# Reordering the boundary between the up and the down projection of an MLP: product order, PSUM banks and the order of DMA loads

## Chip, core and metric

The kernel runs on one NeuronCore of a Trainium2 chip. The metric is the device time of one execution in microseconds (us); a comparison takes the median of several executions. The kernel is written at the level of engine instructions: every engine has its own list of instructions, semaphores tie the lists together, and what is issued first on an engine runs first.

## The reference, cut to what matters

The layer is one block of a decoder trunk on 1024 tokens of width 1024 in float32. Two attention parts and a cross attention come first. The change touches only the MLP and its seam:

```python
x = x + relu(RMSNorm(x) @ w_up)^2 @ w_down     # w_up 1024 x 4096, w_down 4096 x 1024
y = RMSNorm(x)
```

## The kernel before

**Split products.** Each float32 operand is kept as a high and a low part, and a product of two blocks is three matmuls: high*high, high*low, low*high. ScalarE (ACT) makes the high part by a copy with rounding, VectorE (DVE) the low part by a subtraction.

**Up projection.** The 4096 columns are cut into 16 quads (`QUADS`) of 256 columns. A quad is a 2x2 block product done with seven block products P1 to P7 and sums around them (a Strassen-Winograd scheme) instead of eight. One block product (`up_product`, L1306) is 12 matmuls of 128x128 weights against 512 tokens. `up_order` is the hand-written order of products on TensorE (PE); `up_dve_order` and `up_act_order` are the orders of the work around them on DVE and ACT. P1 and P2 share one bank (P2 is added onto P1 in PSUM, so it waits until ACT has copied P1 out, step `p1`), P6, P7 and P4 share one, P5 and P3 share one (`up_bank`). The DVE steps V, U3, C12, C22 and C21 (`tensor_op`, L2215) turn the banks into the four blocks A12, A11, A12, A11 and A21 of the activation in the tile `asq`; ACT applies relu and square. Steps `AS` make the sums S1 to S4 of the squared blocks in `a_f`; steps `Ahi` and `Alo` split blocks and sums into `a_hi` and `a_lo`. `a_f` and `a_lo` share their bytes, so the sums of a quad wait until the low sums of the quad before have been stored to DRAM (semaphore `op_stored["S"][1]`).

**Stores.** The GpSimd (POOL) queue stores `a_hi` and `a_lo` to the DRAM buffer `op_rows`, in the order A22, A1, S, high before low: 256, 256, 512, 512, 1024 and 1024 KB a quad. The last quad's stores are held back until later.

**Down projection.** Four groups of seven parts, 28 parts in all (`down_part`, L1383), each 48 matmuls. A part needs an activation operand, loaded from `op_rows` by `op_load` into one of three places `opA` (two DMAs of 1024 KB, high and low), and a weight operand `opB` made from quarters of `w_down` (B11, B21, B12, B22, 1024 KB each, `w_quarter`) or differences of them: ACT makes its high part (`op_hi_out`, L1667), DVE its low part (`op_lo_out`, L2154). Part 0 takes A11 and B11, part 1 takes A12 and B21, part 2 takes S1 and B12 - B11, part 3 takes S2 and a difference with B22. DVE adds each part's four banks into the residual tile X (`part_add`, L2185 and L2192). X was spilled to DRAM (`x_rows`) during the up projection, because its place held other operands, and comes back at the boundary.

**The seam.** All loads go through the SyncE (SP) queue, in program order: SP waits on a count of finished products, then issues. The order is B11 (after the last but one quad's P3), operand 0 high (after the last quad's P1), operand 0 low (after P2), the first halves of X tiles 4 to 7, B21, operand 1 (high and low), then after P7 B12, after all products operand 2, B22, the second halves of X tiles 4 to 7, whole rows of X tiles 0 to 3; then operand 3 as soon as part 0 is done. ACT makes opB 1 after its last `Ahi` step, DVE makes its low part after its last `Alo` step.

```python
            sp.wait_ge(up_done, up_count(QUADS - 1, "P2"))
            op_load(0, (1,))
            for t in range(4, TT):
                x_return(t, 0, 0)
            w_quarter("B21", B21, 0, 0, 0)
            op_load(1)
```

Of the kernel before, what the change touches and what calls it, by code (L numbers as in the profile page):

```python
# [33 lines left out]
T = 1024  # L34
# [3 lines left out]
HALF = 512  # L38
# [152 lines left out]
def up_order():  # L191

    steps = [("P1", 0), ("P2", 0), ("N", 7), ("P3", 0), ("P5", 0), ("P6", 0), ("P7", 0), ("P5", 1), ("P4", 0), ("P1", 1),
             ("P6", 1), ("P2", 1), ("P7", 1), ("P5", 2), ("P4", 1), ("P3", 1)]
    for q in range(2, QUADS):
        steps += [("P1", q), ("P6", q), ("P2", q), ("P7", q)]
        if q + 1 < QUADS:
            steps.append(("P5", q + 1))
        steps += [("P4", q), ("P3", q)]
    return steps  # L200


def up_dve_order():
# [9 lines left out]
    for q in range(2, QUADS):  # L213
        a, w = q - 1, q + 1
        more = w < QUADS
        steps += [("C12", a), ("AS", a, "S1"), ("AS", a, "S3"), ("AS", a, "S2"), ("AS", a, "S4"), ("Alo", a, "A22")]
        if more:
            steps.append(("Sum", w, "S1"))
        steps += [("Alo", a, "A1"), ("V", q)]
        if more:  # L220
            steps += [("Sum", w, "S2"), ("Wlo", w, "S1")]
        steps += [("Alo", a, "S"), ("U3", q), ("C22", q)]
        if more:
            steps += [("Sum", w, "S3"), ("Sum", w, "S4"), ("Wlo", w, "f1"), ("C21", q), ("Wlo", w, "f2"), ("Wlo", w, "S24")]
        else:
            steps += [("B", 0), ("C21", q)]
    a = QUADS - 1
    return steps + [("C12", a), ("AS", a, "S1"), ("AS", a, "S3"), ("AS", a, "S2"), ("AS", a, "S4"), ("Alo", a, "A22"),
                    ("Alo", a, "A1"), ("Alo", a, "S")]


def up_act_order():
# [7 lines left out]
    for q in range(2, QUADS):  # L240
        a, w = q - 1, q + 1
        more = w < QUADS
        steps += [("relu", a, "A12"), ("sq", a, "A12"), ("p1", q), ("Ahi", a, "A1")]
        if more:
            steps.append(("Whi", w, "S1"))
        steps += [("Ahi", a, "S"), ("Whi", w, "f1") if more else ("B", 0), ("relu", q, "A22"), ("sq", q, "A22"),
                  ("relu", q, "A11"), ("sq", q, "A11"), ("Ahi", q, "A22")]
        if more:
            steps += [("Whi", w, "f2"), ("Whi", w, "S24")]
        steps += [("relu", q, "A21"), ("sq", q, "A21")]  # L250
    a = QUADS - 1
    return steps + [("relu", a, "A12"), ("sq", a, "A12"), ("Ahi", a, "A1"), ("Ahi", a, "S")]


def up_count(q, name):

    return [ev for ev in up_order() if ev[0] != "N"].index((name, q)) + 1
# [8 lines left out]
def hybrid_layer(nc, x, mem, g_mix, w_in, b_forget, w_out, g_xattn, g_mem, w_xq, w_xk, w_xv, w_xo,  # L266
# [131 lines left out]
    with ExitStack() as ctx:  # L398
        def sem(name):
            return ctx.enter_context(nc.semaphore(name))  # L400
# [73 lines left out]
        x_spilled = [sem(f"x_spilled{i}") for i in range(TT // 2)]  # L474
        x_back = [sem(f"x_back{i}") for i in range(2)]
        t_sum = {name: sem(f"t_sum_{name}") for name in ("T1", "T2", "T4")}
# [215 lines left out]
        def _(sp):  # L692
# [218 lines left out]
        def _(pe):  # L911
# [387 lines left out]
            def up_product(q, name):  # L1299

                (wh, wl), (th, tl) = up_weight(q, name), up_right(name)
                opens = name in ("P1", "P5", "P6") or (name in ("P2", "P3") and not q)
                for k in range(4):
# [6 lines left out]
            for name, q in up_order():  # L1310
# [12 lines left out]
                elif name == "P2":  # L1323
                    if q:
                        pe.wait_ge(p1_out, q + 1)
                    else:
                        pe.wait_ge(tile_out, G_XO[1] + TT)
                    up_product(q, name)
                elif name == "P3":
                    pe.wait_ge(up_lo["S24"], q + 1)  # L1330
                    if q:
                        pe.wait_ge(c_made["A11"], q + 1)
                    else:
                        pe.wait_ge(late_lo, TT // 2)
                    up_product(q, name)
                elif name == "P4":
                    pe.wait_ge(up_lo["f2"], q + 1)
                    pe.wait_ge(u3_made, q + 1)
                    if not q:
# [27 lines left out]
            def down_part(n):  # L1367
# [3 lines left out]
                for s in range(4):  # L1371
                    if n >= 2:
                        pe.wait_ge(part_out, 4 * (n - 2) + s + 1)
                    elif n == 0 and s >= 2:
                        pe.wait_ge(c_made["A12"], QUADS + s - 2)
                    elif n == 1 and s == 0:
                        pe.wait_ge(a_relu["A22"], QUADS)
                    elif n == 1 and s == 2:
                        pe.wait_ge(c_made["A21"], QUADS)
# [12 lines left out]
        def _(act):  # L1392
# [276 lines left out]
            for kind, q, *name in up_act_order():  # L1669
# [21 lines left out]
                elif kind == "relu":  # L1691
                    if name == "A22" and q:
                        act.wait_ge(up_done, up_count(q, "P2"))
                        act.wait_ge(a_lo_done, ops_upto(q - 1, "A22"))
                        src = up_bank(q, "P2")
                    else:
                        act.wait_ge(c_made[name], q + (2 if name == "A12" else 1))
                        src = a_tile(name)
# [37 lines left out]
        def _(dve):  # L1736
# [439 lines left out]
            def part_add(n, s):  # L2176
# [3 lines left out]
                dve.wait_ge(part_done, 4 * n + s + 1)  # L2180
                if n in (0, 2) and s == 0:
                    dve.wait_ge(x_back[n // 2], (64, 128)[n // 2])
                if pos == 0:
# [33 lines left out]
            for kind, q, *name in up_dve_order():  # L2217
# [13 lines left out]
                elif kind == "C11":  # L2231
                    dve.wait_ge(p1_out, q + 1)
                    dve.wait_ge(up_done, up_count(q, "P2"))
                    tensor_op(a_tile("A22"), up_bank(q, "P2"), a_tile("A21"), ALU.add, c_made["A22"])
                elif kind == "V":
# [6 lines left out]
                elif kind == "C12":  # L2242
                    dve.wait_ge(v_made, q + 1)
                    if q:
                        dve.wait_ge(up_done, up_count(q, "P3"))
                    else:
                        dve.wait_ge(up_done, up_count(0, "P5"))
                    tensor_op(a_tile("A12"), up_bank(q, "P5"), a_tile("A12"), ALU.add, c_made["A12"])
                    if not q:
                        dve.wait_ge(c_made["A12"], 1)  # L2250
                        tensor_op(a_tile("A12"), up_bank(q, "P3"), a_tile("A12"), ALU.add, c_made["A12"])
# [3 lines left out]
                elif kind == "C22":  # L2255
                    dve.wait_ge(u3_made, q + 1)
                    tensor_op(a_tile("A11"), up_bank(q, "P5"), a_tile("A11"), ALU.add, c_made["A11"])
                elif kind == "C21":
                    dve.wait_ge(up_done, up_count(q, "P4"))
                    tensor_op(a_tile("A21"), up_bank(q, "P4"), a_tile("A21"), ALU.add, c_made["A21"])  # L2260
                elif kind == "AS":
# [95 lines left out]
```

## Time and profile before

| | us |
|---|---|
| median of 3 runs | 1613.56 |
| lowest, highest | 1612.50, 1614.55 |
| the profiled execution's own time | 1615.15 |
| its span, first to last instruction | 1613.4 |
| PE busy in the span | 1569.9 (97%) |
| DVE busy | 969.9 (60%) |
| ACT busy | 721.8 (45%) |

The span begins with the first and ends with the last instruction; 1.75 us of the profiled execution's own time lie outside it. The up projection's products end at about 1293 us of the span, the down projection's last matmul at 1605.8 us. Times in the rows below are microseconds from the span's start. In a row of PE, a start is exact, and the 0.39 us of one 128x512 matmul is its latency: in a dense stretch they start 0.227 us apart.

### The profile page before, as it was taken

What the parts mean: (1) busy time and instruction counts of PE and PEld (TensorE: products, weight loads), DVE (VectorE), ACT (ScalarE), POOL (GpSimd) and SP (SyncE); (2) the same over time, 40 slices, a digit from 0 to 9 for tenths busy, and PEclk for the clock granted to TensorE, in tenths of its full rate; (3) what the DMA queues carried; (4) which work ended last, traced back from release to release, by engine and by line L of the source; (5) the groups of instructions that cost most, each with busy time, mean ns of one, the idle gap of its engine ahead of it and who ended that gap; (6) DMA issues with size and microseconds to landing.
All of it is one profiled execution on the core that took longest, in us unless ns stands there. A gap on an engine that the chain in (4) does not pass through costs nothing.

```text
span 1613.4 us, 20975 instructions
## 1 busy us (share of the span) xinstructions
PE 1569.9 (97%) x8168; PEld 1333.4 (83%) x8168; DVE 969.9 (60%) x1583; ACT 721.8 (45%) x1154; POOL 65.1 (4%) x100
## 2 busy tenths in 40 slices
PE   6999999999999999999999998999999989999998
PEld 5888888888888788898888886788888878888886
DVE  6544444444444443663244568888888877576877
ACT  5645555455554651342132355566666631212113
POOL 0000000000000000000000000222222200000000
PEclk9999999999999899999999999999999999999999
DMA  5211110111100133052120041677777799776754
GB/s 189 56 27 29 28 27 16 27 29 29 27 17 26 39 127 109 27 156 78 39 66 1 30 140 48 245 236 237 253 253 253 272 393 360 280 285 227 255 196 157
DMA packets 153948, 213.32 MB, mean 132 GB/s; under 512 B 6480, under 2 KB 91600, under 8 KB 153840
## 3 DMA queue, kind: packets, MB, share of 16 engines
q1 hardware_dynamic: 137984, 153.34, 28.8%
q0 software_dynamic: 15872, 58.73, 9.9%
q8 instruction: 61, 1.00, 0.3%
q14 instruction: 31, 0.25, 0.0%
HBM read 144.80 MB, written 67.76 MB: 132 GB/s over the span
## 4 chain that ended last, share of the span: by engine, by line
PE 86%; DVE 5%; ACT 3%; SPq 2%; DMA 2%; issue 1%; DVEq 0%; ACTq 0%
PE psG L934 14%; PE psS L1383 8%; PE psO L1306 7%; PE psO L1127 7%; PE psG L1306 5%; PE psG L1383 5%; PE psO L1383 4%; PE psS L1306 4%; PE psG L916 4%; PE psG L917 4%; PE psG L918 4%; PE psS L1057 4%; PE psG L1033 3%; PE psS L946 2%; PE psS L945 2%; PE psG L1257 2%
## 5 line engine op out<-in xcount | busy, mean ns | idle before, releaser
L1127 PEld LDWEIGHTS psO<-V,pT 128*128 128x128 f32 x1152 | 147.8, 193 | 16.6 <-ACT pT L1501 6.6
L1501 ACT ACTIVATE pT<-psS 128x128 f32<-128x128 f32 (+7 forms) x128 | 80.1, 625 | 160.7 <-PE psS L1057 160.6
L1127 PE MATMUL psO<-V,pT 128*128 128x64 f32 x1152 | 145.4, 272 | 2.5 <-ACT pT L1501 2.4
L934 PE MATMUL psG<-act_hi,w_lo 128*128 128x512 f32 x344 | 144.1, 419 | 0.0
L934 PE MATMUL psG<-act_hi,w_hi 128*128 128x512 f32 x344 | 142.0, 413 | 0.0
L934 PE MATMUL psG<-act_lo,w_hi 128*128 128x512 f32 x344 | 139.1, 404 | 0.0
L1471 ACT ACTIVATE S<-S,row_max 128x128 f32<-128x128 f32 (+6 forms) x120 | 92.5, 771 | 70.6 <-DVE row_max L1870 70.6
L1870 DVE CUSTOM_DVE_ANT_1 S<-psS,X 128x256 f32<-128x256 f32 (+4 forms) x98 | 80.5, 821 | 59.5 <-PE psS L946 59.2
L1383 PE MATMUL psS<-opB_hi,act_hi 128*128 128x512 f32 x320 | 100.3, 389 | 2.2 <-DMA act_hi<-op_rows 2.2
L1738 DVE TENSOR_TENSOR w_lo<-raw,w_hi 128x1024 fp32r<-128x1024 f32 x61 | 74.5, 1222 | 38.2 <-ACT w_hi L1396 22.8
L1905 DVE TENSOR_SCALAR X<-psO,row_inv 128x64 f32<-128x64 f32 x128 | 36.3, 284 | 92.8 <-PE psO L1127 89.9
L1057 PE MATMUL psS<-ident,S 128*128 128x128 f32 x537 | 80.1, 276 | 1.8 <-ACT S L1471 1.6
L902 POOL DMA_DIRECT2D op_rows<-a_hi x48 | 32.5, 678 | 1121.4 <-ACT a_hi L1717 1059.2
L1482 ACT ACTIVATE w_hi<-raw 128x1024 fp32r<-128x1024 f32 x35 | 36.7, 1055 | 90.9 <-PE psG L918 72.6
L934 PEld LDWEIGHTS psG<-act_lo,w_hi 128*128 128x128 f32 x344 | 65.0, 189 | 9.8
L1383 PEld LDWEIGHTS psS<-opB_hi,act_hi 128*128 128x128 f32 x320 | 60.1, 188 | 15.1 <-DMA act_hi<-op_rows 2.6
L934 PEld LDWEIGHTS psG<-act_hi,w_lo 128*128 128x128 f32 x344 | 65.0, 189 | 8.5
L934 PEld LDWEIGHTS psG<-act_hi,w_hi 128*128 128x128 f32 x344 | 65.3, 190 | 7.8
L1057 PEld LDWEIGHTS psS<-ident,S 128*128 128x128 f32 x537 | 63.3, 142 | 8.1 <-ACT S L1471 3.4
L1699 ACT ACTIVATE asq<-asq 128x512 f32<-128x512 f32 x49 | 31.0, 633 | 84.7 <-DVE asq L2215 84.7
L945 PE MATMUL psS<-khh,qhl 128*128 128x512 f32 (+3 forms) x192 | 66.6, 347 | 0.2 <-DVE V L1824 0.2
L946 PE MATMUL psS<-klb,qb 68*128 68x512 f32 (+3 forms) x192 | 65.4, 352 | 0.0
(331 smaller groups left out, 3980.2 us busy)
## 6 DMA issues: line engine op xcount, KB each, us to landing
act_hi<-op_rows SPq DMA_DIRECT2D x38, 1024.0 KB, 7.6
act_lo<-op_rows SPq DMA_DIRECT2D x18, 1024.0 KB, 7.4
wf<-in_w_up_dram SPq DMA_DIRECT2D x32, 512.0 KB, 5.3
op_rows<-a_hi POOLq DMA_DIRECT2D x16, 1024.0 KB, 6.5
op_rows<-a_lo POOLq DMA_DIRECT2D x16, 1024.0 KB, 7.8
raw<-in_w_in_dram SPq DMA_DIRECT2D x22, 512.0 KB, 4.0
op_rows<-a_hi POOLq DMA_DIRECT2D x16, 512.0 KB, 3.4
op_rows<-a_lo POOLq DMA_DIRECT2D x16, 512.0 KB, 4.3
```

Of the source, the lines that this page charges most:

```text
L916: nc.tensor.matmul(dst, sh, mh, start=(k == 0), stop=False)
L934: mm = nc.tensor.matmul(dst, a, b, start=(r == 0), stop=(r == 23))
L945: nc.tensor.matmul(dst, qhl[par][h][:, rows_q], khh[par][h][:, keys], start=True, stop=False)
L946: mm = nc.tensor.matmul(dst, qb_[par][h][:, rows_q], klb[par][h][:, keys], start=False, stop=True)
L1057: mm = nc.tensor.transpose(psS[u % 2][:, b * P:(b + 1) * P], S_of(which, u)[:, b * P:(b + 1) * P], ident[:])
L1127: mm = nc.tensor.matmul(psO[:, u % 2, 0:HEAD], pT[:, b * P:(b + 1) * P], V[par][:, b, h * HEAD:(h + 1) * HEAD], start=(b == 0), stop=(b == ...
L1306: mm = nc.tensor.matmul(up_bank(q, name), a[:, cs], b[:, k, :], start=(opens and k == 0 and r == 0), stop=(k == 3 and r == 2), skip_group_ ...
L1383: mm = nc.tensor.matmul(part_bank(n, s), a_op[a][:, k, tok], b_op[b][:, k, :], start=(k == 0 and r == 0), stop=(k == 3 and r == 2))
L1471: nc.scalar.activation(S_of(which, u), S_of(which, u), ACT.Exp, bias=row_max[:, u % 2:u % 2 + 1], scale=-1.0, accum_out=row_sum[:, u % 2:u ...
L1501: nc.scalar.activation(pT[:, first:n], psS[u % 2][:, first:n], ACT.Copy).then_inc(pT_done, 1)
L1738: nc.vector.tensor_tensor(dst, src, hi.bitcast(f32), ALU.subtract).then_inc(sem_, 1)
L1870: nc.vector.tensor_tensor_reduce(out=blocks(S_of(which, u)), in0=blocks(psS[u % 2][:, 0:n * P]), in1=rows, scale=-1.0, scalar=3.0e38, op0= ...
```

## The change

The last quad (15) is treated apart. Its P1 runs ahead of quad 14's P3, and its products then run in the order P2, P6, P3, P7, P4. Its P2 and P4 take one half of the bank pair `psS[1]` and its P3 the other, so each opens a sum of its own and no longer adds onto an earlier product; DVE makes the additions instead (a new step C11, a second addition in C12, C21 from U3). C22 now follows C21. On SP, operand 0 high goes first, then B11, operand 0 low and the whole of operand 1, and only then X's first halves and B21; operand 2 no longer waits for the last product. X comes back in three parts: the first halves of tiles 0 to 3 go behind operand 3, and DVE waits for them at part 5. The core of the diff:

```diff
-    for q in range(2, QUADS):
-        steps += [("P1", q), ("P6", q), ("P2", q), ("P7", q)]
...
+    for q in range(2, QUADS - 1):
+        steps += [("P1", q), ("P6", q), ("P2", q), ("P7", q), ("P5", q + 1), ("P4", q)]
+        if q + 2 < QUADS:
+            steps.append(("P3", q))
+    q = QUADS - 1
+    return steps + [("P1", q), ("P3", q - 1), ("P2", q), ("P6", q), ("P3", q), ("P7", q), ("P4", q)]
...                                                                    # up_dve_order
+    q = QUADS - 1
+    a = q - 1
+    return steps + [("AS", a, "S1"), ("AS", a, "S3"), ("AS", a, "S2"), ("C12", a), ("AS", a, "S4"), ("Alo", a, "A22"),
+                    ("Alo", a, "A1"), ("V", q), ("C11", q), ("Alo", a, "S"), ("C12", q), ("U3", q), ("B", 0), ("C21", q), ("C22", q),
+                    ("AS", q, "S1"), ("AS", q, "S3"), ("AS", q, "S2"), ("AS", q, "S4"), ("Alo", q, "A22"), ("Alo", q, "A1"),
+                    ("Alo", q, "S")]
...                                                                    # up_act_order
+    return steps + [("p1", q), ("relu", a, "A12"), ("sq", a, "A12"), ("Ahi", a, "A1"), ("Ahi", a, "S"), ("relu", q, "A22"),
+                    ("sq", q, "A22"), ("Ahi", q, "A22"), ("B", 0), ("relu", q, "A12"), ("sq", q, "A12"), ("relu", q, "A21"),
+                    ("sq", q, "A21"), ("relu", q, "A11"), ("sq", q, "A11"), ("Ahi", q, "A1"), ("Ahi", q, "S")]
...                                                                    # up_bank
+            if q == QUADS - 1 and name in ("P2", "P3", "P4"):
+                half = int(name == "P3")
+                return psS[1][:, half * HALF:(half + 1) * HALF]
...                                                                    # part_bank
-            low = (psS[1][:, 0:HALF], psS[1][:, HALF:T], psS[0][:, 0:HALF], psS[0][:, HALF:T])
+            low = (psS[0][:, 0:HALF], psS[0][:, HALF:T], psS[1][:, HALF:T], psS[1][:, 0:HALF])
...                                                                    # SP
+            sp.wait_ge(up_done, up_count(QUADS - 1, "P1"))
+            op_load(0, (0,))
             sp.wait_ge(up_done, up_count(QUADS - 2, "P3"))
             w_quarter("B11", B11, 0, 1, 0)
-            sp.wait_ge(up_done, up_count(QUADS - 1, "P1"))
-            op_load(0, (0,))
             sp.wait_ge(up_done, up_count(QUADS - 1, "P2"))
             op_load(0, (1,))
+            op_load(1)
+            sp.wait_ge(up_done, up_count(QUADS - 1, "P6"))
             for t in range(4, TT):
                 x_return(t, 0, 0)
             w_quarter("B21", B21, 0, 0, 0)
-            op_load(1)
             sp.wait_ge(up_done, up_count(QUADS - 1, "P7"))
             w_quarter("B12", B12, 0, 1, 1)
-            sp.wait_ge(up_done, UP_PRODUCTS)
             op_load(2)
             w_quarter("B22", B22, 0, 0, 1)
             for t in range(4, TT):
                 x_return(t, 1, 1)
+            sp.wait_ge(up_done, UP_PRODUCTS)
             for t in range(4):
-                sp.dma_start(X[:, t, :], x_rows[t]).then_inc(x_back[1], 16)
+                x_return(t, 1, 1)
             for n in range(N_PARTS - 3):
                 g, pos = divmod(n, 7)
                 sp.wait_ge(part_done, 4 * (n + 1))
                 op_load(n + 3)
+                if n == 0:
+                    for t in range(4):
+                        x_return(t, 0, 2)
...                                                                    # PE, P4 and down_part
+                    if q < QUADS - 1:
+                        pe.wait_ge(u3_made, q + 1)
+                    else:
+                        pe.wait_ge(c_made["A22"], 2)
...
+                    elif n == 0:
+                        pe.wait_ge(c_made["A12"], (QUADS, QUADS + 1, QUADS + 2, QUADS + 2)[s])
+                        if s == 1:
+                            pe.wait_ge(c_made["A11"], QUADS)
+                        elif s == 3:
+                            pe.wait_ge(c_made["A21"], QUADS)
...                                                                    # DVE, part_add and C12
+                if n in (0, 2, 5) and s == 0:
+                    i = (0, 2, 5).index(n)
+                    dve.wait_ge(x_back[i], (64, 128, 64)[i])
...
+                    apart = q in (0, QUADS - 1)
+                    dve.wait_ge(up_done, up_count(q, "P5" if apart else "P3"))
+                    tensor_op(a_tile("A12"), up_bank(q, "P5"), a_tile("A12"), ALU.add, c_made["A12"])
+                    if apart:
+                        dve.wait_ge(c_made["A12"], 1 if not q else q + 2)
                         dve.wait_ge(up_done, up_count(q, "P3"))
```

## Rows read from the trace of the kernel before

**Rows 1.** The page: busy us of each engine, share of the span, instructions.

```profile
PE 1569.9 (97%) x8168; PEld 1333.4 (83%) x8168; DVE 969.9 (60%) x1583; ACT 721.8 (45%) x1154; POOL 65.1 (4%) x100
```

**Rows 2.** Waits of PE from 1280 to 1345: total us, times, longest.

```profile
PE psS L1383 <- DMA act_hi<-op_rows: 2.2, 1, 2.2
PE psG L1383 <- DMA act_hi<-op_rows: 2.1, 1, 2.1
PE psG L1383 <- DMA act_lo<-op_rows: 1.0, 1, 1.0
PE psO L1306 <- DVE asq L2215: 0.9, 1, 0.9
```

**Rows 3.** The chain that ended last: start us, us, what, instructions.

```profile
1273.18 2.72 PE psS L1306 x12
...
1315.55 16.26 DMA act_hi<-op_rows
...
1331.85 7.36 PE psG L1383 x24
...
1344.65 10.88 PE psS L1383 x48
...
1600.33 5.45 PE psO L1383 x24
```

**Rows 4.** Windows: busy us of PE, PEld, DVE, ACT, POOL; PE clock, DMA share, GB/s.

```profile
1274.00:1278.00 4.00, 4.00 (x19) 3.31 (x18) 4.00 (x6) 2.36 (x4) 0.00 (x0) 1.00 0.29 16
1278.00:1302.20 24.20, 21.15 (x92) 16.93 (x91) 15.24 (x17) 13.47 (x16) 3.50 (x5) 1.00 1.03 389
1302.20:1331.80 29.60, 26.56 (x116) 21.32 (x114) 23.62 (x23) 9.92 (x9) 0.00 (x0) 1.00 1.05 391
1331.90:1339.20 7.30, 7.30 (x25) 5.85 (x26) 4.91 (x4) 0.00 (x0) 0.00 (x0) 0.77 1.05 387
...
550.60:564.20 13.60, 12.25 (x52) 10.83 (x49) 7.39 (x17) 8.69 (x18) 0.00 (x0) 0.50 0.20 58
```

**Rows 5.** SP's issues in order of time: start us, us, what, DMAs.

```profile
1275.93 0.37 SPq L841 DMA_DIRECT2D qB<-in_w_down_dram  x1
...
1284.09 0.37 SPq L837 DMA_DIRECT2D act_hi<-op_rows  x1
1284.83 6.33 SPq L845 DMA_DIRECT2D X<-x_rows  x4
1291.20 1.33 SPq L841 DMA_DIRECT2D qB<-in_w_down_dram  x1
```

**Rows 6.** DMA issues: KB each, median us to landing (B21; operand 1; S low store).

```profile
qB<-in_w_down_dram SPq DMA_DIRECT2D x1, 1024.0 KB, 11.0
...
act_lo<-op_rows SPq DMA_DIRECT2D x1, 1024.0 KB, 12.3
...
op_rows<-a_lo POOLq DMA_DIRECT2D x1, 1024.0 KB, 12.9
```

**Rows 7.** Timeline of PE, ACT, DVE and POOL around parts 0 and 1.

```profile
1284.78 0.75 POOL L902 DMA_DIRECT2D op_rows<-a_lo  x1 [1.54 <-DVE a_lo L1738]
...
1295.52 0.50 PE L1383 MATMUL psS<-opB_hi,act_hi 128*128 128x512 f32 x1 [2.17 <-DMA act_hi<-op_rows]
...
1297.81 1.29 DVE L2215 TENSOR_TENSOR a_f<-asq 128x512 f32<-128x512 f32 x2 [3.66 <-DMA op_rows<-a_lo]
...
1302.42 1.90 ACT L1667 ACTIVATE opB_hi<-qB 128x2048 fp32r<-128x2048 f32 x1
...
1304.76 2.28 DVE L2154 TENSOR_TENSOR opB_lo<-qB,opB_hi 128x2048 fp32r<-128x2048 f32 x1
...
1307.66 0.50 PE L1383 MATMUL psG<-opB_hi,act_lo 128*128 128x512 f32 x1 [0.96 <-DMA act_lo<-op_rows]
```

**Rows 8.** Timeline of DVE: C12 of quad 14; U3 of quad 15.

```profile
1276.09 0.69 DVE L2215 TENSOR_TENSOR asq<-psS,asq 128x512 f32<-128x512 f32 x1
...
1286.82 0.69 DVE L2215 TENSOR_TENSOR asq<-psO,asq 128x512 f32<-128x512 f32 x1 [2.33 <-PE psO L1306]
```

More of the change, by code:

```diff
@@ L212, in up_dve_order @@
              ("Wlo", 2, "S24")]
-    for q in range(2, QUADS):
+    for q in range(2, QUADS - 1):
         a, w = q - 1, q + 1
[L215 to L229, printed above, removed]
+        steps += [("C12", a), ("AS", a, "S1"), ("AS", a, "S3"), ("AS", a, "S2"), ("AS", a, "S4"), ("Alo", a, "A22"),
+                  ("Sum", w, "S1"), ("Alo", a, "A1"), ("V", q), ("Sum", w, "S2"), ("Wlo", w, "S1"), ("Alo", a, "S"), ("U3", q),
+                  ("C22", q), ("Sum", w, "S3"), ("Sum", w, "S4"), ("Wlo", w, "f1"), ("C21", q), ("Wlo", w, "f2"),
+                  ("Wlo", w, "S24")]
+    q = QUADS - 1
[4 more added lines that the diff above has]
+                    ("Alo", q, "S")]
 def up_act_order():
@@ L239, in up_act_order @@
              ("relu", 1, "A21"), ("sq", 1, "A21")]
-    for q in range(2, QUADS):
+    for q in range(2, QUADS - 1):
         a, w = q - 1, q + 1
[L242 to L252, printed above, removed]
+        steps += [("relu", a, "A12"), ("sq", a, "A12"), ("p1", q), ("Ahi", a, "A1"), ("Whi", w, "S1"), ("Ahi", a, "S"),
+                  ("Whi", w, "f1"), ("relu", q, "A22"), ("sq", q, "A22"), ("relu", q, "A11"), ("sq", q, "A11"), ("Ahi", q, "A22"),
+                  ("Whi", w, "f2"), ("Whi", w, "S24"), ("relu", q, "A21"), ("sq", q, "A21")]
+    q = QUADS - 1
+    a = q - 1
+    return steps + [("p1", q), ("relu", a, "A12"), ("sq", a, "A12"), ("Ahi", a, "A1"), ("Ahi", a, "S"), ("relu", q, "A22"),
+                    ("sq", q, "A22"), ("Ahi", q, "A22"), ("B", 0), ("relu", q, "A12"), ("sq", q, "A12"), ("relu", q, "A21"),
+                    ("sq", q, "A21"), ("relu", q, "A11"), ("sq", q, "A11"), ("Ahi", q, "A1"), ("Ahi", q, "S")]
 def up_count(q, name):
@@ L474, in hybrid_layer @@
         x_spilled = [sem(f"x_spilled{i}") for i in range(TT // 2)]
-        x_back = [sem(f"x_back{i}") for i in range(2)]
+        x_back = [sem(f"x_back{i}") for i in range(3)]
         t_sum = {name: sem(f"t_sum_{name}") for name in ("T1", "T2", "T4")}
@@ L1301, in up_product @@
                 (wh, wl), (th, tl) = up_weight(q, name), up_right(name)
-                opens = name in ("P1", "P5", "P6") or (name in ("P2", "P3") and not q)
+                opens = name in ("P1", "P5", "P6") or (name in ("P2", "P3", "P4") and q in (0, QUADS - 1) and (q, name) != (0, "P4"))
                 for k in range(4):
@@ L1323, in _ @@
                 elif name == "P2":
-                    if q:
+                    if not q:
+                        pe.wait_ge(tile_out, G_XO[1] + TT)
+                    elif q < QUADS - 1:
                         pe.wait_ge(p1_out, q + 1)
-                    else:
-                        pe.wait_ge(tile_out, G_XO[1] + TT)
                     up_product(q, name)
@@ L1330, in _ @@
                     pe.wait_ge(up_lo["S24"], q + 1)
-                    if q:
+                    if not q:
+                        pe.wait_ge(late_lo, TT // 2)
+                    elif q < QUADS - 1:
                         pe.wait_ge(c_made["A11"], q + 1)
-                    else:
-                        pe.wait_ge(late_lo, TT // 2)
                     up_product(q, name)
@@ L1373, in down_part @@
                         pe.wait_ge(part_out, 4 * (n - 2) + s + 1)
-                    elif n == 0 and s >= 2:
-                        pe.wait_ge(c_made["A12"], QUADS + s - 2)
+                    elif n == 0:
[4 more added lines that the diff above has]
+                            pe.wait_ge(c_made["A21"], QUADS)
                     elif n == 1 and s == 0:
                         pe.wait_ge(a_relu["A22"], QUADS)
+                        pe.wait_ge(p1_out, QUADS)
                     elif n == 1 and s == 2:
@@ L1691, in _ @@
                 elif kind == "relu":
-                    if name == "A22" and q:
+                    if name == "A22" and q in (0, QUADS - 1):
+                        act.wait_ge(c_made["A22"], 1 if not q else 2)
+                        src = a_tile(name)
+                    elif name == "A22":
                         act.wait_ge(up_done, up_count(q, "P2"))
@@ L1696, in _ @@
                     else:
-                        act.wait_ge(c_made[name], q + (2 if name == "A12" else 1))
+                        act.wait_ge(c_made[name], q + (1 if name != "A12" else 2 if q < QUADS - 1 else 3))
                         src = a_tile(name)
@@ L2233, in _ @@
                     dve.wait_ge(up_done, up_count(q, "P2"))
+                    if q:
+                        dve.wait_ge(a_sum, 4 * q)
+                        dve.wait_ge(a_lo_done, ops_upto(q - 1, "A22"))
                     tensor_op(a_tile("A22"), up_bank(q, "P2"), a_tile("A21"), ALU.add, c_made["A22"])
@@ L2256, in _ @@
                     dve.wait_ge(u3_made, q + 1)
+                    if q == QUADS - 1:
+                        dve.wait_ge(c_made["A21"], QUADS)
                     tensor_op(a_tile("A11"), up_bank(q, "P5"), a_tile("A11"), ALU.add, c_made["A11"])
@@ L2259, in _ @@
                     dve.wait_ge(up_done, up_count(q, "P4"))
-                    tensor_op(a_tile("A21"), up_bank(q, "P4"), a_tile("A21"), ALU.add, c_made["A21"])
+                    if q == QUADS - 1:
+                        dve.wait_ge(u3_made, QUADS)
+                    tensor_op(a_tile("A21"), up_bank(q, "P4"), a_tile("A11" if q == QUADS - 1 else "A21"), ALU.add, c_made["A21"])
                 elif kind == "AS":
```

13 lines of the change are left out of this document (removed).

## The prediction, written before the changed kernel was run

> **What bounds the kernel now.** The page comes first: PE is busy for 97% of the span [rows 1], so only places where PE stands still or runs slowly can give time back. The waits of PE around the seam come second [rows 2]: four idle spells, 0.9 us before the last quad's P4, 2.2 us before part 0, 1.0 us before part 1, 2.1 us before part 3, 6.2 us in all. Three of the four end with a DMA. Third, the chain [rows 3]: after part 3 it is PE alone, from 1344.65 to the end of the row at 1600.33, 5.45 us long, which is 1605.78. That is 261.1 us for the 24 parts that are left, 10.88 us each, the 48-matmul length that the row at 1344.65 shows. Nothing is to be had behind part 3. Before it, the row at 1331.85 has 7.36 us for 24 matmuls that cost 5.44 us elsewhere: PE had come out of its wait at the lower clock (mean grant 0.77 [rows 4]), which cost 1.92 us. So the whole prize at this seam is 6.2 + 1.9 = 8.1 us, 0.5% of the time.
>
> The fourth view decides what part of it can be had: the windows [rows 4]. From 1274 to 1278 the DMA engines move 16 GB/s. From 1278 to 1331.8 they move 389 to 391 GB/s at a busy share of 1.03 to 1.05, without a break. The loads of the seam stand in one line behind each other, and 1 MiB (1.0486 MB) takes 1.0486/0.389 = 2.70 us of it. The landings show the line: B21, issued at 1291.20, lands 11.0 us later at 1302.2; the first half of operand 1, issued behind it at 1292.58, lands 12.3 us later at 1304.9, one 2.7 us step on [rows 5 to 7]. Whoever moves ahead in this line pushes another back.
>
> **The change part by part.** *PE's order.* Quad 14's P3 stood at 1273.18 [rows 3]. From there the new order has seven products of 2.72 us, P1, P3(14), P2, P6, P3, P7, P4: end at 1292.2. Before, PE began its wait for part 0 at 1295.52 - 2.17 = 1293.35 [rows 7]: 1.1 us gained. P4's wait for U3 is gone, since P4 now needs only C11. DVE sets part 0's start: U3 after P7 (end 1289.5), 0.69 us, then 2.28 us for part 0's low weight operand [rows 7, 8]: 1292.6 instead of 1295.52. Part 0 would then end at 1292.6 + 10.88 = 1303.5. All this is worth something only if part 1 can begin then.
>
> *SP's order.* Part 1 needs operand 1 and B21. Before, 3 MiB of loads (B11, operand 0) and 1 MiB of X stood ahead of B21, and operand 1 behind it. Now operand 1's 2 MiB stand ahead of X and B21. The line starts no sooner: the first load is still released by the product that ends before 1275.93 [rows 5], and the engines are full from 1278 on in either order. So operand 1 comes some 5.4 us sooner and B21 later by 2 x 2.70 = 5.4 us, at 1307.6. Behind B21 come ACT's high part and DVE's low part. Before, B21 landed at 1302.2, ACT began at 1302.42, took 1.90 us, and DVE's 2.28 us began at 1304.76 [rows 7], some 0.4 us later than ACT's end, since DVE was finishing a low part of its own. That is 0.22 + 1.90 + 0.1 + 2.28 = 4.5 us from landing to operand: part 1 can begin at 1307.6 + 4.5 = 1312.1, against 1307.66. PE idles 8.6 us ahead of it, and what part 0 gained is lost with it. The stall of operand 1's low half, 1.0 us, is gone; what is late next is B21.
>
> *DVE's and ACT's order.* The second way to part 1's operand goes through the stores. The sums of quad 15 wait for quad 14's last low store: issued at 1284.78, landed 12.9 us later, DVE released at 1297.81, and from there 1304.76 + 2.28 - 1297.81 = 9.23 us to part 1's low operand [rows 6, 7]. Now C12(14) comes one product later (1278.8 against 1276.09 [rows 8]), and V and C11 stand ahead of that low part: its store goes out some 3.2 us later, at 1288.0. If its landing moves by 3 to 4 us, to about 1301 or 1302, the operand is there at 1310 to 1311, just under the 1312.1 above. Lower bound: nothing else on the engines, 3.25 MiB of stores, no earlier than 1295. Upper: stores and loads share the engines evenly, 3.25 x 2 x 2.70 = 17.5 us from about 1286, that is 1303.5 and a landing up to 1305, operand at 1314. I keep 1312.1.
>
> *Smaller edits.* One addition more in C11, one more in C12, 0.69 us each, and relu from SBUF: they lie in DVE's waits (2.33 us before U3 [rows 8], 3.66 us before the sums [rows 7]); without that cover they are 1.4 us on part 0's start, inside 8.6 us of slack. Part 0's second bank now waits for C22, behind C21: 1292.6 + 2 x 0.69 = 1294.0, needed at 1295.3. X's first halves of tiles 0 to 3, 1 MiB, no longer stand ahead of operand 3: that lands at 1331.85 - 2.7 = 1329.1, needed after parts 1 and 2, at 1312.1 + 21.8 = 1333.9. So the wait before part 3 goes, but nothing is gained from it. Those halves themselves land one or two steps later, by 1334.5, and DVE asks for them at part 5, past 1355. SP's new wait for P6 (done at 1284.1) holds back X, B21 and B12, but the line ahead of them is some 3 MiB long by then, so it costs nothing. X's first halves of tiles 4 to 7, just ahead of B21, land at about 1305, before DVE gets to them.
>
> *The clock.* After 2.13 us of idle PE ran at the lower clock and lost 1.92 us; after 2.17 us before part 0 it did not [rows 2 to 4]. An idle spell four times as long I charge with the 1.92 us of the nearest row. Bounds: nothing, as after part 0's wait, and 6.8 us, half of the longest low stretch of the trace, 13.6 us at grant 0.50 [rows 4].
>
> The Trainium skill, page "TensorE: Matmul & The Clock Gate", section "HAM oscillation — how this bites in real kernels", says that a wait for a DMA between two bursts of matmuls sends PE back to half clock and the next burst starts slow. By that rule the 1.92 us are due; by the row of part 0's wait alone they would be 0 and the sum 0.1 us.
>
> *The sum.* Part 3 ends at 1312.1 + 3 x 10.88 + 1.92 = 1346.7 against 1344.65: 2.0 us later, and everything behind it is the same 261.1 us. Own time of the execution: 1615.15 + 2.0 = 1617.2. The profiled execution stands 1.59 us above the median of the runs, so the median becomes 1613.56 + 2.0 = **1615.6 us**, 0.12% slower. A measurement of this kernel tells about 0.2%, 3.2 us, from no change: no difference. Own range: with no clock loss 1613.7; with the operand at 1314 and 1.92 us, 1617.5.
>
> **The rivals.** *Slower: the stores, or the clock, cost more.* The load ring is now full when quad 14's stores start, and before it held less: B11 and operand 0's first half were out, the second half was issued only at 1284.09 [rows 5]. If the last low store lands at 1304 or later, the operand comes at 1313.3 or later and the store decides; from 1304.1 on the sum passes 3.2 us. At 1306 it is 5.2 us, 1618.8. A low clock that lasts 3 us longer adds 1.5 us: 3.5 us, 1617.1. Against it: the B21 path hides the first 1302.9 - 1297.7 = 5.2 us of the store's delay.
>
> *Faster: B21 is not held up.* If loads issued later overtake earlier ones, or the engines had room, B21 lands by about 1299 and part 1 can start at 1303.5. Then parts 0 to 2 run through to 1325.3 and operand 3 ends the last wait at 1329.1: part 3 ends at 1340.0 without, 1341.9 with the clock loss, 4.7 or 2.7 us sooner, 1608.9 to 1610.8. It decides from a part 1 start before 1308.8 (no clock loss). For it: B21's issue need not move much, and X and B21 are released by products that end 1.1 us sooner. Against it: landings in issue order [rows 5 to 7], and the store path, which before gave 1307.0 and now starts 3.2 us later.
>
> The Trainium skill, page "DMA: Bandwidth & Descriptors", section "Queues, rings and completion order", states that completion is not first in, first out per issuing engine. By that rule B21 could overtake; the landings above, one 2.7 us step apart, do not show it.
>
> *No effect as described.* P4's wait or another one on PE keeps the products until 1294: part 1 still starts at 1312.1, time as forecast.
>
> **How the numbers follow.** Forecast with its variants inside 0.2% (the last rival too): 0.52. Slower by more: 0.36, of it the stores 0.22, the clock 0.14. Faster by more: 0.12. The range leaves out the faster rival, 1608.9 to 1610.8, and the far end of the slower one: 1612.0 (B21 1.7 us sooner than reckoned, no clock loss) to 1619.2 (store at 1306, 0.4 us more of clock loss).
>
> **What would show it.** Right: PE without a break from 1273 to 1292, part 0 starting near 1292.6; one idle spell of 8 to 9 us before part 1, ended by DVE's low part of B21; B21 landing near 1307.6; no wait before part 3; a low grant just behind part 1's start. Wrong: B21 landing by 1303; DMA share falling under 1 between 1278 and 1307; the sums of quad 15 released after 1304, which would put the stores in B21's place; or new waits behind part 3.

## The result, and the profile after

The changed kernel takes 1616.97 us (median of 20 runs, 1615.50 to 1617.98), the kernel before 1614.06 us in the runs beside it (20 runs, 1612.50 to 1616.49): a ratio of 1.0017 with an interval of 1.0011 to 1.0023. It is 2.9 us slower, where the prediction said 2.0 us slower. That is under the 0.2% (3.2 us) that the prediction took for no difference, but the interval leaves out 1, so the loss is small and real. The profiled execution's own time is 1617.95 us, its span 1615.8 us. In the rows below line numbers have moved: the matmul of a down part is L1390, of an up product L1305, DVE's operand low part L2164, ACT's high part L1674, `tensor_op` L2226, `op_load` L832, `w_quarter` L836, `x_return` L840.

The page's line of busy times hardly moves against [rows 1] (PE 0.6 us more), so most of the loss is idle time of PE:

```profile
PE 1570.5 (97%) x8168; PEld 1335.0 (83%) x8168; DVE 970.7 (60%) x1585; ACT 721.8 (45%) x1154; POOL 65.1 (4%) x100
```

Waits of PE from 1270 to 1350 (total us, times, longest). The four waits of [rows 2] have become one long one:

```profile
PE psG L1390 <- issue: 7.6, 1, 7.6
PE psS L1390 <- issue: 0.3, 1, 0.3
```

The chain of waits (start us, us, what). PE runs without a break from 1273.79 to 1292.83, part 0 begins at 1293.14, then PE stands for 7.57 us, and the first half of part 1 takes 7.74 us instead of 5.44. Part 3 ends at 1346.79, against 1344.65 in [rows 3]; behind it the 24 parts take the same 261.1 us (1602.47 + 5.45 - 1346.79).

```profile
1273.79 2.72 PE psG L1305 x12
1276.51 5.44 PE psS L1305 x24
...
1293.14 11.14 PE psS L1390 x48
1304.29 7.57 issue
1311.86 7.74 PE psG L1390 x24
...
1346.79 10.88 PE psS L1390 x48
...
1602.47 5.45 PE psO L1390 x24
```

Windows (us, busy us of PE, PEld, DVE, ACT, POOL, then clock, DMA share, GB/s). The DMA engines are nearly as full as in [rows 4] (379 GB/s up to 1302.2, where it was 389). The granted clock is 1.00 when PE stops at 1304, falls while it stands, and is 0.50, the 1.2 GHz level, when part 1 starts:

```profile
1278.00:1302.20 24.20, 23.89 (x106) 19.50 (x105) 12.68 (x14) 13.06 (x16) 3.48 (x5) 1.00 1.00 379
1302.20:1308.00 5.80, 2.09 (x10) 1.39 (x8) 5.06 (x7) 2.68 (x2) 0.00 (x0) 1.00 1.05 395
...
1308.00:1310.00 2.00, 0.00 (x0) 0.00 (x0) 2.00 (x2) 2.00 (x4) 0.00 (x0) 0.83 1.05 387
1312.00:1314.00 2.00, 2.00 (x5) 1.61 (x6) 2.00 (x2) 0.00 (x0) 0.00 (x0) 0.50 1.06 390
```

SP's issues in order of time (start us, us, what, DMAs): operand 1 is now issued at 1282.72, ahead of X and B21, where [rows 5] had it last.

```profile
1282.72 0.92 SPq L832 DMA_DIRECT2D act_lo<-op_rows  x2
1284.70 5.76 SPq L840 DMA_DIRECT2D X<-x_rows  x4
1290.51 1.63 SPq L836 DMA_DIRECT2D qB<-in_w_down_dram  x1
```

Landings (KB each, median us from issue): B21 takes 16.5 us where [rows 6] has 11.0, and lands at 1290.51 + 16.5 = 1307.0. Quad 14's last low store, issued at 1288.55, takes 13.9 us against 12.9.

```profile
qB<-in_w_down_dram SPq DMA_DIRECT2D x1, 1024.0 KB, 16.5
...
op_rows<-a_lo POOLq DMA_DIRECT2D x1, 1024.0 KB, 13.9
```

Timelines of ACT and DVE behind these two landings (start us, us, engine, what; in brackets the idle time before and what ended it). The sums of quad 15 start at 1302.54, 4.7 us later than in [rows 7], B21's high part at 1307.14, its low part at 1309.47. That one ends at 1311.75; PE starts at 1311.86. The profile names no releaser for PE here ("issue"), but the end of `opB_lo` stands right before it.

```profile
1307.14 1.89 ACT L1674 ACTIVATE opB_hi<-qB 128x2048 fp32r<-128x2048 f32 x1
...
1302.54 1.29 DVE L2226 TENSOR_TENSOR a_f<-asq 128x512 f32<-128x512 f32 x2 [8.10 <-DMA op_rows<-a_lo]
...
1307.27 2.29 DVE L1748 TENSOR_TENSOR a_lo<-a_f,a_hi 128x2048 fp32r<-128x2048 f32 x1 [0.30 <-ACT a_hi L1727]
1309.47 2.28 DVE L2164 TENSOR_TENSOR opB_lo<-qB,opB_hi 128x2048 fp32r<-128x2048 f32 x1
```

So two ways reach part 1's low operand almost together. By B21 alone it would be there at 1307.0 + 0.14 + 1.89 + 0.1 + 2.28 = 1311.4; by the store, the sums and the low parts that DVE's list puts first, at 1302.54 + 9.21 = 1311.75, the same length as the 9.23 us of [rows 7]. (The 0.14 us is not a delay behind the landing alone, since ACT ends its step before at that moment, 1305.32 + 1.91 us. But two runs below in which B21 alone decides have 4.4 us from its landing to part 1, which gives the same 1311.4.) The experiments have to part these two, and the clock.

### The profile page after: what moved, and what is told of

It is laid out like the page before. It is cut to its first block, busy times and chain, and to the rows that moved or that the text cites. A ratio compares the mean times of both kernels' runs of the same rounds, so it can differ in the third digit from the quotient of the medians.

```text
span 1615.8 us, 20988 instructions
## 1 busy us (share of the span) xinstructions
PE 1570.5 (97%) x8168; PEld 1335.0 (83%) x8168; DVE 970.7 (60%) x1585; ACT 721.8 (45%) x1154; POOL 65.1 (4%) x100
## 3 DMA queue, kind: packets, MB, share of 16 engines
q1 hardware_dynamic: 138560, 153.34, 28.7%
## 4 chain that ended last, share of the span: by engine, by line
PE 89%; DVE 5%; ACT 3%; issue 2%; DMA 1%; SPq 0%; DVEq 0%; ACTq 0%
PE psG L933 14%; PE psS L1390 9%; PE psO L1305 7%; PE psO L1126 7%; PE psS L1305 5%; PE psG L1390 5%; PE psG L1305 5%; PE psO L1390 5%; PE psG L915 4%; PE psG L916 4%; PE psG L917 4%; PE psS L1056 4%; PE psG L1032 3%; PE psS L945 2%; PE psS L944 2%
## 5 line engine op out<-in xcount | busy, mean ns | idle before, releaser
L1390 PE MATMUL psS<-opB_hi,act_hi 128*128 128x512 f32 x320 | 100.2, 389 | 0.3 <-issue 0.3
L1390 PEld LDWEIGHTS psS<-opB_hi,act_hi 128*128 128x128 f32 x320 | 60.1, 188 | 13.1 <-issue 0.7
```

Source lines behind the costliest of these rows:

```text
L1390: mm = nc.tensor.matmul(part_bank(n, s), a_op[a][:, k, tok], b_op[b][:, k, :], start=(k == 0 and r == 0), stop=(k == 3 and r == 2))
```

## The experiments

The seam begins anywhere from 1274.1 to 1276.8 us of a span, so the table counts from the seam's own start, the issue of its first load on SP (1275.93 before [rows 5], 1276.55 after). Each entry is a start or landing read from the one trace of that run, less this start; a landing is an issue plus the time to land. The ratios are medians of 7 to 20 runs.

| kernel | sums released | B21 landed | part 1 starts | part 4 starts | ratio to before (interval) |
|---|---|---|---|---|---|
| before | 21.9 | 26.3 | 31.7 | 68.7 | 1 |
| changed | 26.0 | 30.5 | 35.3 | 70.2 | 1.0017 (1.0011 to 1.0023) |
| SP order undone | 24.3 | 25.9 | 33.6 | 69.0 | 1.0000 (0.9991 to 1.0009) |
| weights before low sums | 25.4 | 30.7 | 35.1 | 69.8 | 1.0019 (1.0010 to 1.0028) |
| both | 24.1 | 25.9 | 31.3 | 65.8 | 0.9989 (0.9980 to 0.9998) |
| PE kept busy | 26.2 | 30.5 | 35.5 | 68.4 | 1.0007 (0.9998 to 1.0016) |
| only operand 1 ahead | 20.7 | 31.3 | 35.7 | 70.2 | 1.0014 (1.0005 to 1.0023) |
| X whole ahead of operand 3 | 25.3 | 31.3 | 35.7 | 70.9 | 1.0018 (1.0008 to 1.0027) |
| B21 first | 24.3 | 20.9 | 29.3 | 64.1 | 0.9983 (0.9974 to 0.9992) |
| operand 3 ahead of X | 23.5 | 20.7 | 28.5 | 63.6 | 0.9981 (0.9972 to 0.9990) |
| operand 4 ahead of X | 23.7 | 20.9 | 28.7 | 62.1 | 0.9973 (0.9962 to 0.9984) |

**SP's order undone**, the rest of the change kept:

```diff
             op_load(0, (1,))
-            op_load(1)
             sp.wait_ge(up_done, up_count(QUADS - 1, "P6"))
...
             w_quarter("B21", B21, 0, 0, 0)
+            op_load(1)
```

> The changed kernel, with X's first halves and B21 again ahead of operand 1 on SP. Theory (B21 and the store of the last low sums hold part 1 back equally long): B21 lands some 5 us sooner, near 1301.5, but the sums of quad 15 are still released near 1302.5 and part 1 still starts near 1311.8; no change against the changed kernel, ratio to the kernel before 1.0015 to 1.002. Rival (B21's place alone, as the prediction's sum had it): part 1 starts at operand 1's landing, near 1307.5, part 3 ends 4.3 us sooner, ratio 0.999.

1613.89 us, ratio 1.0000: neither of the two expectations. In the medians the whole loss is gone, so SP's order is what costs. In the trace B21 lands 4.6 us sooner than in the changed kernel, but part 1 starts only 1.7 us sooner, by just what the sums are released sooner. They are released sooner because the store that they wait for lands in 12.1 us instead of 13.9:

```profile
op_rows<-a_lo POOLq DMA_DIRECT2D x1, 1024.0 KB, 12.1
```

By the loads alone, which the prediction has as the cause, part 1 could have started when operand 1's low half landed, at 1306.23 or 31.3 us of the seam (B21's operand would be there at 25.9 + 4.5 = 30.4); it came at 33.6. DVE's timeline of this run shows that B21's low part waits for nothing but its place in DVE's list, 6.95 us behind the sums:

```profile
1299.18 1.29 DVE L2226 TENSOR_TENSOR a_f<-asq 128x512 f32<-128x512 f32 x2 [6.36 <-DMA op_rows<-a_lo]
...
1303.92 2.29 DVE L1748 TENSOR_TENSOR a_lo<-a_f,a_hi 128x2048 fp32r<-128x2048 f32 x1 [0.30 <-ACT a_hi L1727]
1306.13 2.29 DVE L2164 TENSOR_TENSOR opB_lo<-qB,opB_hi 128x2048 fp32r<-128x2048 f32 x1
```

From the sums' start to part 1 it is 9.3 us here and 9.3 us in the changed kernel: the store's path decides here, by 2.3 us over the loads.

**Part 1's weights made before the low sums**, SP's order as changed. ACT's and DVE's steps for opB 1 move ahead (and out of the loop over parts):

```diff
-                    ("AS", q, "S1"), ("AS", q, "S3"), ("AS", q, "S2"), ("AS", q, "S4"), ("Alo", q, "A22"), ("Alo", q, "A1"),
+                    ("AS", q, "S1"), ("AS", q, "S3"), ("AS", q, "S2"), ("AS", q, "S4"), ("B", 1), ("Alo", q, "A22"), ("Alo", q, "A1"),
...
-                    ("sq", q, "A21"), ("relu", q, "A11"), ("sq", q, "A11"), ("Ahi", q, "A1"), ("Ahi", q, "S")]
+                    ("sq", q, "A21"), ("relu", q, "A11"), ("sq", q, "A11"), ("Ahi", q, "A1"), ("B", 1), ("Ahi", q, "S")]
...
-                if n + 1 < N_PARTS:
+                if 0 < n < N_PARTS - 1:
```

> The changed kernel with its SP order, but on DVE part 1's low weight operand stands right behind the sums of quad 15 and ahead of their low parts, and on ACT its high part stands ahead of the high part of the sums. Theory (two ways tie): the operand still waits for B21, landed near 1307.0, and is ready near 1311.5; part 1 starts within 0.5 us of the changed kernel's 1311.86, ratio to the kernel before 1.0015 to 1.002. Rival (the store path alone): the operand is ready near 1307.5, part 1 starts 4 us sooner, ratio 0.999.

1617.31 us, ratio 1.0019. With the low sums out of the way PE still stands for 7.3 us, as expected; DVE itself now waits, 4.65 us for ACT's high part of B21, with B21 landing at 1305.45 and part 1 starting 4.4 us behind it, at 1309.85:

```profile
1307.45 2.29 DVE L2164 TENSOR_TENSOR opB_lo<-qB,opB_hi 128x2048 fp32r<-128x2048 f32 x1 [4.65 <-ACT opB_hi L1674]
```

**Both** edits together:

> Both edits of the two runs before: X and B21 ahead of operand 1, and part 1's weight operand ahead of the low sums. Theory (two ways tie): only now does part 1 start sooner, at 1307.5 to 1308, set by operand 1's landing; PE's idle spell shrinks from 7.6 to about 3.5 us, the ratio to the kernel before is 0.999 to 1.000. Rival (something else holds part 1, for example operand 1's activation half or the banks): part 1 stays near 1311.8, ratio 1.0017.

1611.70 us, ratio 0.9989. Only with both ways shortened does part 1 start 4.0 us sooner; then operand 1's own low half ends the wait, 3.5 us, as the chain shows:

```profile
1287.67 17.67 DMA act_lo<-op_rows
1305.34 0.04 issue
1305.38 7.33 PE psG L1390 x24
```

**PE kept busy** through the idle time: 30 more matmuls ahead of part 1, whose result part 1 overwrites, nothing else changed (the three waits ahead of them are left out below).

```diff
+                if n == 1:
...
+                    for _ in range(30):
+                        nc.tensor.matmul(psG[0][:], a_hi[:, 2, 0:P], a_hi[:, 2, :], start=True, stop=True)
```

> The changed kernel with 30 additional matmuls of 128x512 on PE between part 0 and part 1, into part 1's first bank, which part 1 then opens anew; they fill 6.8 of the 7.6 us in which PE idles. Theory: the idle spell costs more than its length, since PE comes out of it at the lower clock: 24 matmuls took 7.74 us instead of 5.44. With PE kept busy the grant stays at 1.00 and part 3 ends 2.3 us sooner; ratio to the kernel before 1.0002 to 1.0006. Rival (the lower clock comes from elsewhere, or the additional matmuls run into part 1): the 24 matmuls still take over 7 us or part 1 starts later, ratio 1.0017 or more.

1615.40 us, ratio 1.0007. Part 1 starts as late as before the edit, but runs at the full clock, 5.73 us for the first 24 matmuls instead of 7.74. That prices the clock loss at 2.0 us in the trace and at 1.6 us in the medians (1.0017 less 1.0007, a little more left than expected; the two intervals overlap slightly):

```profile
1303.57 6.80 PE psG L1400 x30
1310.37 0.93 issue
1311.30 5.73 PE psG L1390 x24
```

**Only operand 1 ahead**, on the kernel before: one line of its SP list moved, nothing else of the change.

```diff
             op_load(0, (1,))
+            op_load(1)
             for t in range(4, TT):
                 x_return(t, 0, 0)
             w_quarter("B21", B21, 0, 0, 0)
-            op_load(1)
```

> The kernel before with one edit alone: operand 1 ahead of X's first halves and B21 on SP. Theory (B21's place in the line is enough): B21 lands 5 us later than before, at about 30.5 us behind the release of the first load of the seam (the end of quad 15's P1), part 1 starts at about 35 us behind it instead of 31.7, PE idles 6 to 8 us there although no product has moved; ratio to the kernel before 1.0005 to 1.0015. Rival (the new order of products and of DVE's steps, by its later store, is what costs): part 1 starts within 1 us of before, ratio 0.9995 to 1.0005.

1616.20 us, ratio 1.0014. This one line gives B21's delay, the late part 1 and the slow half of it. PE's idle spell is 3.1 us, not the 6 to 8 that I expected, since part 0 ends later here. The sums are released at 20.7 us, 15 us ahead of part 1, so here B21's landing alone sets it (31.3 + 4.4 = 35.7). Part 0, too, ran partly at the low clock, 12.70 us for its 48 matmuls, behind a 2.5 us wait:

```profile
1295.12 12.70 PE psS L1383 x48
1307.82 3.07 issue
1310.89 7.33 PE psG L1383 x24
```

**X whole ahead of operand 3**, as in the kernel before:

```diff
             for t in range(4):
                 x_return(t, 1, 1)
+                x_return(t, 0, 2)
...
-                if n == 0:
-                    for t in range(4):
-                        x_return(t, 0, 2)
```

> The changed kernel with the first halves of X tiles 0 to 3 again ahead of operand 3. Theory (the prediction's): operand 3 lands 2.7 us later, still before part 3 needs it, since parts 1 and 2 end late; no wait before part 3, part 3 ends where it does in the changed kernel, ratio to the kernel before 1.0012 to 1.0022. Rival (the third part of X's return is worth its 2.7 us): a wait before part 3 appears and the ratio is 1.003.

1617.43 us, ratio 1.0018, and no wait before part 3: the return of X in three parts is worth nothing while part 1 is late. In this trace the two ways to part 1 end in the other order: B21 lands at 31.3 us, and DVE, done with the low sums, waits 1.00 us for its high part. So which of the two is last differs from run to run:

```profile
1309.17 2.29 DVE L2162 TENSOR_TENSOR opB_lo<-qB,opB_hi 128x2048 fp32r<-128x2048 f32 x1 [1.00 <-ACT opB_hi L1672]
```

**B21 first**, then operand 1, then X, with part 1's weights made before the low sums as above:

```diff
-            op_load(1)
             sp.wait_ge(up_done, up_count(QUADS - 1, "P6"))
+            w_quarter("B21", B21, 0, 0, 0)
+            op_load(1)
             for t in range(4, TT):
                 x_return(t, 0, 0)
-            w_quarter("B21", B21, 0, 0, 0)
```

> The changed kernel with B21 first, then operand 1, then X's first halves on SP, and part 1's weight operand ahead of the low sums on DVE and ACT. Theory (the line of loads and the store path are all that held the gain back): part 1 starts near 29 us behind the release of the first load, PE idles about 1.5 us there and keeps its full clock, operand 3 (landing near 52) then ends one more wait of about 1.5 us, part 3 ends near 63.3 us instead of 68.7 before; ratio 0.9962 to 0.9972. Rival (another load or DVE's work for part 2 takes the place of the wait): part 1 starts as early, but a wait of 3 us or more shows before part 2 or 3, ratio 0.998 to 0.9995.

1611.45 us, ratio 0.9983: faster than before, though by less than I expected. The ratio is in the rival's range, but the rival's wait of 3 us or more is not there. Part 1 starts 6.0 us sooner than in the changed kernel, at the full clock, and the next things that are late show among PE's waits: operand 1's low half, and operand 3 before part 3.

```profile
PE psG L1390 <- DMA act_lo<-op_rows: 1.6, 1, 1.6
PE psG L1390 <- DMA act_hi<-op_rows: 1.2, 1, 1.2
```

The profiled span, 1607.7 us, is 1.4 us below the mean span of the eleven runs, 1609.1, so this trace flatters the kernel.

**Operand 3 ahead of X's late halves**, on top of that:

```diff
-            for t in range(4, TT):
-                x_return(t, 1, 1)
-            sp.wait_ge(up_done, UP_PRODUCTS)
-            for t in range(4):
-                x_return(t, 1, 1)
...
                 if n == 0:
+                    for t in (4, 5, 6, 7, 0, 1, 2, 3):
+                        x_return(t, 1, 1)
```

> The kernel of the run before this one (B21 first, weight operand ahead of the low sums), with operand 3 also ahead of X's second halves. Theory: operand 3 lands some 5 us sooner, the wait before part 3 goes, part 3 ends near 61.9 us behind the release of the first load; DVE waits for X's second halves before part 2's sums until about 52, which PE feels only at part 4, 10 us later; ratio 0.9952 to 0.9965. Rival (DVE's delayed sums reach PE): a wait before part 4 eats the gain, ratio as in the run before this one or above.

1611.23 us, ratio 0.9981, no better, as the rival had it but not by its cause: the wait before part 3 is gone, and one before part 4 has taken its place, for operand 4, which now stands behind 3 MiB of X:

```profile
PE psS L1387 <- DMA act_lo<-op_rows: 1.8, 1, 1.8
```

DVE waits 4.24 us for X ahead of part 2's sums in this run; none of PE's waits is put down to it.

**Operand 4 ahead of X's first halves** as well:

```diff
+                if n == 1:
                     for t in range(4):
                         x_return(t, 0, 2)
```

> The kernel of the last run (B21 first, weight operand ahead of the low sums, operand 3 ahead of X's second halves), with X's first halves of tiles 0 to 3 behind operand 4 instead of ahead of it. Theory (the line of loads is what is left): operand 4 lands 2.7 us sooner, the 1.8 us wait before part 4 goes, ratio to the kernel before 0.9965 to 0.9980. Rival (DVE's sums, late by their wait for X, hold part 4 as well): the wait before part 4 stays over 1 us, ratio as in the last run, 0.998.

1609.01 us (7 runs, 1608.62 to 1609.31) against 1613.13 us, ratio 0.9973: it beats both kernels. Against the run before it (0.9981) the intervals overlap; the trace has part 4 1.5 us sooner. What PE still waits for from 1290 to 1600 is this:

```profile
PE psG L1388 <- DMA act_lo<-op_rows: 0.9, 1, 0.9
PE psS L1388 <- issue: 0.5, 2, 0.3
```

**The same kernels again**: before twice, changed once, unaltered, to see how much of a single trace is that execution's own.

> The kernel before once more, for its profile alone: from the release of the first load of the seam to the end of part 3 it had 68.7 us, of which 1.9 us the lower clock at part 3. Theory (whether a wait of 2 us costs the clock differs from execution to execution): the same waits, but low grants at another place or at none, 67 to 70 us. Rival (the low grant belongs to the wait): again 68.7 us with the low grant at part 3 alone.

> The kernel before a third time, as in the run before this one, with the same two expectations.

> The changed kernel once more, for its profile alone: 70.2 us from the release of the first load of the seam to the end of part 3, 7.6 us of idle before part 1, 2.3 us of clock loss behind it. Theory: a wait this long always brings the lower clock, so the same within 0.7 us. Rival (the clock is as changeable here as before): 68.0 to 68.5 us with full grant at part 1.

1612.83, 1613.78 and 1618.30 us. Counted from the seam's start, part 4 starts at 67.5 and 68.3 us in the kernel before and at 70.4 in the changed one; the changed kernel's trace repeats itself (idle 7.75 us, then 7.67 us for 24 matmuls). The sums were released at 20.4 and 20.1 us in these traces of the kernel before, where the first had 21.9, and at 26.2 in the changed one. In the kernel before the low clock wanders. The first trace has it in part 3 [rows 4]; in the second it comes in part 0, behind a wait of 3.0 us, as two windows of that run show, and part 3 runs at full clock behind a wait of 1.4 us; the third has it in part 3 again, behind 2.0 us, and keeps the full clock in part 0 behind 2.7 us. The last line is the first half of part 3 in the second trace.

```profile
1296.00:1298.00 2.00, 2.00 (x7) 1.55 (x6) 1.90 (x4) 0.01 (x1) 0.00 (x0) 0.65 1.05 399
1298.00:1300.00 2.00, 2.00 (x6) 1.57 (x5) 1.70 (x3) 1.90 (x1) 0.00 (x0) 0.50 1.05 399
...
1331.14 5.75 PE psG L1383 x24
```

## Why the prediction was right

The likeliest case came about, by its own steps but for one, the store's path. This execution reaches quad 14's P3, or what now has its slot, 0.61 us later than [rows 3] (1273.79 against 1273.18); that much is taken off below.

- **PE's order.** Products end at 1292.2 and part 0 starts at 1292.5; said were 1292.2 and 1292.6. P4's wait is gone. As said, nothing came of it: with operand 1 behind B21 again the new orders give 1.0000.
- **SP's order.** B21 lands at 1306.4, said 1307.6, and by itself would set part 1 back to 1310.8; part 1 starts at 1311.2, said 1312.1. PE idles 7.6 us, said 8.6. Counted from the seam's start B21 is 4.2 us later, not 5.4. That SP's order is the cause of the loss is shown from both sides: the new products without it give 1.0000, and the one-line edit of the kernel before, which makes B21 5.0 us late, gives 1.0014 of the 1.0017. Putting B21 first makes part 1 early.
- **DVE's and ACT's order.** This term was mis-sized. I had the store release the sums 3 to 4 us later and its path end 1 to 2 us under B21's. Between the two traces compared it was 4.1 us (26.0 against 21.9): 3.2 us from the later issue, as reckoned, and the rest from a landing that took 13.9 instead of 12.9 us. Against the mean of all three traces of the kernel before (20.8), the mean of the two of the changed one (26.1) is 5.3 us later. What the sum left out is that SP's order delays the store too: its landing took 13.2 to 14.0 us in the five traces with operand 1 ahead of B21 and the new products, and 11.4 to 12.2 us in the five with the new products and operand 1 behind B21; why is not shown. The two ways came out 0.3 us apart, the store's last. So B21's place is not the only way by which SP's order acts: undoing that order gave back 1.7 us at part 1 in the trace, not 4.6, and the better version needs both edits.
- **The clock.** I charged 1.92 us; the first half of part 1 lost 7.74 - 5.44 = 2.30 us, and the filler matmuls gave 2.0 us of it back. The other 0.3 us is not clock: behind an idle spell 24 matmuls take 5.73 to 5.75 us at the full clock too, and the 1.92 us, read off 7.36 us in the same way, hold such a 0.3 us as well. The kernel before has one low stretch in each of its three traces, in part 3 or in part 0, so between the two kernels the clock differs by some tenths only. The Trainium skill, page "TensorE: Matmul & The Clock Gate", section "HAM oscillation — how this bites in real kernels", says that a wait for a DMA between bursts, if it is long enough, sends PE back to half clock; the waits of 7.57 and 7.75 us agree. The short waits of the kernel before follow no rule that these traces show: the clock fell behind 2.1, 2.0 and 3.0 us, and stayed up behind 1.4, 2.2 and 2.7 us.
- **Smaller edits.** Additions, X's third part and operand 3 were put at nothing. The whole X ahead of operand 3 again gave 1.0018 for 1.0017.
- **The sum.** Part 3 ends at 1346.2, said 1346.7; that it comes so close is in part luck, since part 1 started 0.9 us sooner than said and the clock took 0.4 us more. The median named, 1615.6 us, starts from 1613.56; in 20 runs the kernel before has 1614.06, which is 0.5 of the 1.4 us that are missing to 1616.97. What the sum lacked lies elsewhere: the time outside the span was 1.73 to 1.91 us in each of the runs of the kernel before that were compared, and 2.10 to 2.24 us in the 20 of the changed kernel, 0.37 us more on average. With it the 2.9 us of the medians are 2.5 us of span and 0.4 us outside. Of the 2.5 us, the seam shows 2.1 (mean of two traces, 70.3, less the mean of three, 68.2); five traces do not settle the other 0.4.

The faster rival, B21 overtaking, did not happen. In every run B21 landed where its place in SP's list put it: 25.9 to 26.8 us after the seam's start behind 4 MiB, 30.5 to 31.3 behind 6 MiB, 20.7 to 20.9 behind 3 MiB. The Trainium skill, page "DMA: Bandwidth & Descriptors", section "Queues, rings and completion order", says that completion is not first in, first out per issuing engine; no run here shows one of the 1 MiB loads passing another, but X's 256 KB loads do pass one. In the changed kernel B22, 1 MiB issued at 1303.72, lands 15.2 us later at 1318.9, and the load of X issued behind it at 1306.36 lands 12.1 us later at 1318.5. The slower rival asked for the store to land at 1304 or later; it landed at 1302.4. Its path still ended last in this trace, by 0.3 us, because B21 came sooner than reckoned, and so it cost nothing beyond the forecast.

## What to carry to other kernels

When the DMA engines are full, moving one load ahead moves another back by about its length (2 MiB moved B21 by 4.2 to 5.0 us, reckoned 5.4); so order loads by when their landing is due, less all that must still be done with them (B21 needed 4.4 us of ACT and DVE work, operand 1 none, and X was not asked for until later). Before a late operand is blamed on one path, look for a second that ends within a microsecond of it: here the load and the store that frees a shared buffer had to be shortened together. After each mended wait, read which operand is late next; three such steps made 0.9973 out of 1.0017, though the second of them alone gained nothing that the medians show.

## What the hardware showed beyond that

SP's own issuing takes longer while loads that it issued are still out; the traces show the two together, and why is not shown. One 1 MiB load takes 0.37 us to issue at the seam's start [rows 5], 1.63 us at 1290.51 in the changed kernel, and four of X's loads 5.76 us. In the run with B21 first these four take 10.84 us, and the chain of waits before part 3 runs back through SP's queue from operand 3's issue at 1313.07:

```profile
1282.74 0.37 SPq L836
...
1285.52 6.68 SPq L840
...
1313.07 0.51 SPq L832
1313.57 0.04 issue
1313.62 13.85 DMA act_hi<-op_rows
```

The extra 0.37 us outside the span is in every kernel built from the changed one (2.10 to 2.28 us in their runs) and not in the one-line edit of the kernel before (1.73 to 1.92 us). The changed program has one semaphore and some instructions more; which of them costs it was not tried.
